# A diffusion-step kernel on one core: every fourth V row of the later latent tiles summed on VectorE

## What was changed

From the second latent tile on (places 128 to 511 of a layer), every fourth place (p % 4 = 3) gets no diagonal and no multiplication on TensorE. VectorE instead multiplies its V rows with the coefficient and adds them to a buffer acc_lat of that tile in SBUF, two places later in its own order (after the dot of place p + 2; the tile's first such place writes the buffer without adding). At the tile's end TensorE adds acc_lat to the PSUM pair with the identity as the stationary operand. The ring's buffer of such a place is freed by VectorE's counter s_vadd instead of s_pv. The buffers acc_lat take over SBUF of scores that are no longer needed.

```diff
--- before.py
+++ after.py
@@ -69,6 +69,7 @@
 DIAGS = 2
 ARAWS = 8
 LAG = 2 * GS
+ADD_EVERY, ADD_LAG = 4, 2
 EPS = 1e-6
 ROPE_THETA = 10000.0
 LOWEST = -3.0e38
@@ -258,6 +259,43 @@
 
 
 PAIR_PLAN = [pair_plan(l) for l in range(DEPTH)]
+
+
+def on_vector(p):
+
+    return p >= PICKS and p % ADD_EVERY == ADD_EVERY - 1
+
+
+def added_counts():
+
+    tensor, vector, after_tensor, after_vector = 0, 0, [], []
+    for l in range(DEPTH):
+        for p in range(NT[LAT] * PICKS):
+            if on_vector(p):
+                vector += 1
+            else:
+                tensor += 1
+            if p >= PICKS and p % PICKS == PICKS - 1:
+                tensor += 1
+            after_tensor.append(tensor)
+            after_vector.append(vector)
+    return after_tensor, after_vector
+
+
+ADDED_TENSOR, ADDED_VECTOR = added_counts()
+
+
+def diagonals():
+
+    counts, n = [], 0
+    for p in range(DEPTH * NT[LAT] * PICKS):
+        counts.append(n)
+        n += not on_vector(p % (NT[LAT] * PICKS))
+    return counts
+
+
+DIAGONAL = diagonals()
+DIAGONAL_PLACE = [p for p in range(DEPTH * NT[LAT] * PICKS) if not on_vector(p % (NT[LAT] * PICKS))]
 
 
 def pair_landings():
@@ -482,6 +520,7 @@
     peer.append(peer_area(LAT, e, q))
     assert q[0] <= area[CTX].end
     out_nat = [place(f"out_nat{t}", [P, D], at=[area[CTX].end + t * PH * 2 * P * 4]) for t in range(NT[LAT])]
+    acc_lat = [None] + [place(f"acc_lat{t}", [P, D], at=[area[CTX].end + (2 * t - 1) * PH * P * 4]) for t in range(1, NT[LAT])]
     peer[LAT].wts = place("wts_lat", [P, NT[LAT], PICKS], at=e)
     peer[LAT].idx = place("idx_lat", [P, NT[LAT], PICKS], U32, at=e)
     uv = [place(f"uvbuf{i}", [P, 2, D], at=e) for i in range(PAIRS)]
@@ -574,6 +613,7 @@
         s_dot = [sem("ctx_dots_done"), sem("lat_dots_done")]
         s_gel, s_diag = sem("gelu_done"), sem("diagonals_ready")
         s_pv = [sem("ctx_v_rows_added"), sem("lat_v_rows_added")]
+        s_vadd = sem("lat_v_rows_added_by_vector")
         s_on2 = sem("expert_out_copied")
         s_ot = [sem(f"expert_out_turned_of{s}") for s in range(2)]
         s_xu = [sem(f"tile_updated_of{s}") for s in range(2)]
@@ -763,7 +803,11 @@
                         hold(pool, s_qm, 2 * (2 * l + LAT + 1) * PH)
                     buffer, freed_by = PAIR_PLAN[l][p]
                     if freed_by is not None:
-                        hold(pool, s_pv[LAT], place_of(l, LAT) + freed_by + 1)
+                        freed = place_of(l, LAT) + freed_by
+                        if on_vector(freed_by):
+                            hold(pool, s_vadd, ADDED_VECTOR[freed])
+                        else:
+                            hold(pool, s_pv[LAT], ADDED_TENSOR[freed])
                     pool.indirect_dma_start(uv[buffer][:, :, :].rearrange("p a d -> p (a d)"), None, uv_rows, bass.IndirectOffsetOnAxis(
                         ap=peer[LAT].idx[:, p // PICKS, p % PICKS:p % PICKS + 1], axis=0)).then_inc(s_guv[buffer], 16)
 
@@ -1131,11 +1175,17 @@
                         pe.wait_ge(s_on2, tile_no(l, s, t))
                     buffer, _ = PAIR_PLAN[l][p]
                     pe.wait_ge(s_guv[buffer], PAIR_LANDED[l][p])
-                    pe.wait_ge(s_diag, p0 + p + 1)
-                    for q in range(2):
-                        last = mm(pair[1][:, q * 512:(q + 1) * 512], diag[p % DIAGS][:, :],
-                                  uv[buffer][:, 1, q * 512:(q + 1) * 512], p % PICKS == 0, p % PICKS == PICKS - 1)
-                    last.then_inc(s_pv[s], 1)
+                    if not on_vector(p):
+                        pe.wait_ge(s_diag, p0 + p + 1)
+                        for q in range(2):
+                            last = mm(pair[1][:, q * 512:(q + 1) * 512], diag[DIAGONAL[p0 + p] % DIAGS][:, :],
+                                      uv[buffer][:, 1, q * 512:(q + 1) * 512], p % PICKS == 0, t == 0 and p % PICKS == PICKS - 1)
+                        last.then_inc(s_pv[s], 1)
+                    if t >= 1 and p % PICKS == PICKS - 1:
+                        pe.wait_ge(s_vadd, ADDED_VECTOR[p0 + p])
+                        for q in range(2):
+                            last = mm(pair[1][:, q * 512:(q + 1) * 512], ident, acc_lat[t][:, q * 512:(q + 1) * 512], False, True)
+                        last.then_inc(s_pv[s], 1)
                     if p % PICKS in (3, 19) and t >= 1:
                         half = p % PICKS // 16
                         if half:
@@ -1398,7 +1448,7 @@
                 s, p0, places = LAT, place_of(l, LAT), NT[LAT] * PICKS
 
                 def sums_copied(t):
-                    act.wait_ge(s_pv[s], (tile_no(l, s, t) + 1) * PICKS)
+                    act.wait_ge(s_pv[s], ADDED_TENSOR[(tile_no(l, s, t) + 1) * PICKS - 1])
                     af(out_nat[t][:, :], pair[1][:, :], ACT.Copy).then_inc(s_on2, 1)
 
                 for p in range(places):
@@ -1409,13 +1459,17 @@
                     act.wait_ge(s_dot[s], p0 + p + 1)
                     af(gel_lat[:, c:c + 1], araw_lat[:, c:c + 1], ACT.Gelu_apprx_tanh)
                     act.drain()
-                    af(coef_lat[:, c:c + 1], gel_lat[:, c:c + 1], ACT.Copy, scale=peer[s].wts[:, t, w:w + 1])
+                    last = af(coef_lat[:, c:c + 1], gel_lat[:, c:c + 1], ACT.Copy, scale=peer[s].wts[:, t, w:w + 1])
+                    if on_vector(p):
+                        last.then_inc(s_diag, 1)
                     if w == 0 and t >= 1:
                         sums_copied(t - 1)
-                    act.drain()
-                    if p >= DIAGS:
-                        act.wait_ge(s_pv[s], p0 + p - DIAGS + 1)
-                    af(diag[p % DIAGS][:, :], ident, ACT.Copy, scale=coef_lat[:, c:c + 1]).then_inc(s_diag, 1)
+                    if not on_vector(p):
+                        act.drain()
+                        n = DIAGONAL[p0 + p]
+                        if n >= DIAGS:
+                            act.wait_ge(s_pv[s], ADDED_TENSOR[DIAGONAL_PLACE[n - DIAGS]])
+                        af(diag[n % DIAGS][:, :], ident, ACT.Copy, scale=coef_lat[:, c:c + 1]).then_inc(s_diag, 1)
                     if p in EXP_AFTER:
                         exps(l, s, EXP_AFTER[p])
                 yield lat_added(places - 1) + 3.0
@@ -1793,6 +1847,17 @@
                     yield ctx_place(l, PICKS + LAG) + 6.0 + 4.0 * half
                     update(l, s, 0, half)
 
+            def add_row(l, p):
+                t, c = p // PICKS, p % ARAWS
+                row, at = uv[PAIR_PLAN[l][p][0]][:, 1, :], acc_lat[t][:, :]
+                dve.wait_ge(s_diag, place_of(l, LAT) + p + 1)
+                if p % PICKS < ADD_EVERY:
+                    last = ts(at, row, coef_lat[:, c:c + 1], None, ALU.mult)
+                else:
+                    last = stt(at, row, coef_lat[:, c:c + 1], at, ALU.mult, ALU.add)
+                last.then_inc(s_vadd, 1)
+                dve.drain()
+
             def latent_sums(l):
                 s, places = LAT, NT[LAT] * PICKS
                 yield from choose(l, s, 0, clock(LAT_CHOOSE, LAT_CHOOSE_PACE))
@@ -1813,10 +1878,15 @@
                     if p >= ARAWS:
                         dve.wait_ge(s_diag, place_of(l, s) + p - ARAWS + 1)
                     dot(uv[buffer][:, 0, :], xnat0[:, :, :] if t == 0 else natural(s, t), araw_lat[:, p % ARAWS:p % ARAWS + 1], s_dot[s])
+                    if p >= ADD_LAG and on_vector(p - ADD_LAG):
+                        add_row(l, p - ADD_LAG)
                     while due is not None and (due <= lat_place(p + 0.5) or p + 1 in UNIT_AT[s]):
                         due = next(picking, None)
                     if t >= 1 and p % PICKS in (15, 27):
                         update(l, s, t - 1, p % PICKS // 16)
+                for p in range(places - ADD_LAG, places):
+                    if on_vector(p):
+                        add_row(l, p)
                 for half in range(2):
                     yield lat_added(places) + 2.0 + 4.0 * half
                     update(l, s, NT[s] - 1, half)
```

## The program it belongs to

```python
def block(args):
    xb, ib, wb = args
    a = jax.nn.gelu(jnp.einsum('nd,nhkd->nhk', xb, expert_u[ib]).astype(jnp.float32))
    coef = (wb * a).astype(xb.dtype)
    return jnp.einsum('nhk,nhkd->nd', coef, expert_v[ib])
```

## The kernel as it stood

| | before |
|---|---|
| median of 3 runs | 4702.42 us |
| profiled execution: its span | 4697.6 us |
| PE busy | 3877.9 us, 83% |
| VectorE (DVE) busy | 3065.3 us, 65% |
| ScalarE (ACT) busy | 1730.0 us, 37% |
| GpSimd (POOL) busy | 1971.9 us, 42% |
| DMA | 1585.54 MB, mean 338 GB/s |

### Its profile

One profiled execution on the slowest core, in us unless ns is written; L12 is line 12 of the kernel. 1 busy time (PEld: TensorE's weight loads), 2 busy tenths in 40 slices (PEclk: granted clock), 3 DMA queues, 4 the chain that ended last, 5 costly groups with the idle time before them and its releaser, 6 DMA issues.

```text
span 4697.6 us, 44029 instructions
## 1 busy us (share of the span) xinstructions
PE 3877.9 (83%) x11544; PEld 1869.1 (40%) x11544; DVE 3065.3 (65%) x6695; ACT 1730.0 (37%) x4320; POOL 1971.9 (42%) x1618
## 2 busy tenths in 40 slices
PE   5798779979988878888787689899997777777776
PEld 3675444434433333344352345444442222222222
DVE  8727888786576656655667767781456766666654
ACT  2433332313344444454334234231244333333333
POOL 0000556502344344433444434560245556555663
PEclk8799889989999999989999899899999999999999
DMA  8662879957999999999999766892599999999997
GB/s 311 222 210 97 298 277 389 355 205 286 375 410 394 384 384 398 397 397 386 408 392 384 264 232 227 314 375 85 229 366 405 414 421 421 417 412 413 421 413 310
DMA packets 278457, 1585.54 MB, mean 338 GB/s; under 512 B 31296, under 2 KB 38976, under 8 KB 130112
## 3 DMA queue, kind: packets, MB, share of 16 engines
q0 software_dynamic: 229344, 1394.71, 74.6%
q1 hardware_dynamic: 44256, 183.81, 10.5%
q10 hardware_dynamic: 4608, 4.20, 0.3%
HBM read 1577.87 MB, written 4.72 MB: 337 GB/s over the span
## 4 chain that ended last, share of the span: by engine, by line
PE 36%; DMA 25%; issue 9%; DVE 8%; POOL 6%; ACT 5%; DVEq 3%; ACTq 1%; POOLq 0%
PE pair L795 34%; DMA uvbuf<-in_expert_uv,idx_lat 18%; DMA uvbuf_slot<-in_expert_uv,idx_lat 4%; POOL uvbuf L767 4%; ACT L1175 2%; POOL uvbuf_slot L767 2%; DVE acc L1790 1%; DVE uvbuf L1741 1%; DMA uvbuf_low<-in_expert_uv,idx_lat 1%; PE pair L931 1%; ACT diag L1175 1%; DVE ubuf_ctx L1741 1%; DVEq L1784 1%; PE pair L936 1%; DMA vbuf_ctx<-in_expert_v,idx_ctx 1%
## 5 line engine op out<-in xcount | busy, mean ns | idle before, releaser
L795 PE MATMUL pair<-uvbuf,diag 128*128 128x512 f32 x3240 | 1580.3, 625 | 394.8 <-ACT diag L1175 393.4
L767 POOL DMA_INDIRECT uvbuf<-in_expert_uv,idx_lat x810 | 1046.6, 1292 | 1186.0 <-PE pair L795 890.2
L1741 DVE CUSTOM_DVE_ANT_0 uvbuf<-hT,uvbuf 128x1024 f32<-128x1024 f32 x593 | 725.2, 1224 | 592.3 <-DMA uvbuf<-in_expert_uv,idx_lat 580.7
L795 PEld LDWEIGHTS pair<-uvbuf,diag 128*128 128x128 f32 x3240 | 593.9, 197 | 1293.1 <-issue 1279.7
L1175 ACT ACTIVATE gel_lat<-araw_lat 128x1 f32<-128x1 f32 x1024 | 205.1, 200 | 1201.0 <-DVE araw_lat L1741 1197.9
L795 PE MATMUL pair<-hT,slot 128*128 128x512 f32 (+1 forms) x2048 | 575.9, 440 | 21.3 <-DVE hT L1474 15.6
L1175 ACT ACTIVATE diag<-cst,coef_lat 128x128 f32<-128x128 f32 x1024 | 411.2, 402 | 319.6 <-PE pair L795 260.9
L741 POOL DMA_INDIRECT ubuf_ctx<-in_expert_u,idx_ctx x256 | 294.4, 1150 | 487.2 <-DVE araw L1741 307.0
L1175 ACT ACT_TABLE_LOAD x322 | 413.1, 1283 | 45.8 <-DVE mT_lat L1638 15.3
L795 PEld LDWEIGHTS pair<-hT,slot 128*128 128x128 f32 x2048 | 317.4, 195 | 276.9 <-issue 266.4
L795 PE MATMUL pair<-uvbuf_slot,diag 128*128 128x512 f32 x656 | 318.4, 610 | 95.0 <-ACT diag L1175 94.9
(11 more groups left out here) (324 smaller groups left out, 3667.1 us busy)
## 6 DMA issues: line engine op xcount, KB each, us to landing
slot<-in_w_query SPq DMA_DIRECT2D x32, 1024.0 KB, 4.9
modw<-in_w_mod_turned POOLq DMA_DIRECT2D x28, 1024.0 KB, 5.7
slot<-in_w_qk SPq DMA_DIRECT2D x16, 1024.0 KB, 5.8
slot<-in_w_v SPq DMA_DIRECT2D x16, 1024.0 KB, 6.1
slot<-in_w_r SPq DMA_DIRECT2D x16, 1024.0 KB, 7.8
wraw<-in_w_zg SPq DMA_DIRECT2D x32, 512.0 KB, 6.6
wraw<-in_w_zf SPq DMA_DIRECT2D x32, 512.0 KB, 6.7
wraw<-in_w_gla_out SPq DMA_DIRECT2D x32, 512.0 KB, 6.7
```

The source lines that it names most:

```text
L767: pool.indirect_dma_start(uv[buffer][:, :, :].rearrange("p a d -> p (a d)"), None, uv_rows, bass.IndirectOffsetOnAxis(ap=peer[LAT].idx[:, ...
L795: return pe.matmul(out, lhsT, rhs, start=first, stop=last)
L1741: v.tensor_tensor_reduce(rows_of, x, rows_of, 1.0, 0.0, ALU.mult, ALU.add, result).then_inc(done, 1)
```

## Measured

New time over old: 1.0076, so slower.

The kernel with the change takes 4736.4 us (median); its ratio to the kernel before is 1.0076, with a 95% interval of 1.0060 to 1.0092: slower by about 0.8%, some 36 us. One of its four executions was slow (5838.55 us at a granted clock of 0.604); it counts in the median and is left out of the ratio. The profiled execution is the quickest one of the changed kernel, with a span of 4726.3 us, 28.7 us more than that of before.

A forecast was written before the change was run, and what follows sets the result against it. The prediction took the gathers (DMA) to set the pace: 4702 us before, + 10 for longer-held buffers, + 1 for the last tile's end, + 2 for first-layer tile ends, - 3 for TensorE's shorter queue = 4712 us, range 4684 to 4748.

The forecast's parts named there:

- Second layer unmoved: Second layer: DMA always busy (418 GB/s) with nine gathers, 23 us, in flight, so neither relief nor longer hold shows.
- Hold longer by 1 us a place: First layer's ring: vector places freed some 4 us later, gathers behind wait too; 1 us a place on average.
- The price of that hold: First layer: a third of a gather less in flight lowers the DMA share by about a hundredth, +10 us.
- VectorE's sums off the path: VectorE has room for 192 sums of 1.28 us, about 247 us, being busy 125 to 130 of 200 us; no cost.
- The relief of TensorE worth 3 us: A shorter queue on TensorE, relieved of 192 places, gives 3 us back.
- the other side: First layer: if TensorE's queue keeps buffers occupied, relief fills DMA gaps, about 4680 us; chance of any faster result 0.27.
- The end: Last tile's end: waits for one sum instead of a diagonal, +1 us.
- the ends of the first layer's tiles: First layer's tile ends: cost 1 or 2 us, entered in the sum as 2 us.

## Afterwards

### Why the prediction was right in direction and too small

The forecast was 4712 us, in a range of 4684 to 4748: 10 us for buffers that are held longer, 3 us for the ends of tiles, less 3 us for a relieved TensorE. The measured 4736.4 us lies in the range, but the loss is 36 us and not 10.

**The main cause.** The change makes a gather wait longer for its buffer. In the first layer six buffers go round among the places (a place is one gather of 128 experts' rows); the V rows of every fourth place are now summed after the dot two places later, and the buffers come free in order, so the gathers behind wait too. The time from a landing to the next gather into the same buffer rose from 7.57 to 8.60 us on average, the pace from 2.90 to 2.98 us a place, and the three changed tiles from 1111.6 to 1139.7 us: 28.2 of the 28.7 us by which the profiled executions differ. Putting the sum one place earlier in VectorE's order, and nothing else, brought this hold back to 7.75 us, the three tiles to 1113.6 us and the ratio of the time to that of the kernel before from 1.0076 to 1.0015. Adding only the sums and the wait to the kernel before, with TensorE's work untouched, gave 1.0082; the sums without the wait gave 1.0027.

**Second layer unmoved: right.** The forecast said that there, with nine gathers in flight, nothing would show. From the first dot to the last it took 1314.8 us before and 1312.3 us after, at 418 GB/s in the middle window of both.

**Hold longer by 1 us a place: right on average, not in its parts.** The forecast had some 4 us more for every fourth place, which gives its average of 1 us; 1.03 us was measured. But the buffers of the places that VectorE sums are held only 2.2 us longer, and most of the rest falls to the places right behind them, from 7.75 to 9.00 us. That the average came out even so was luck.

**The price of that hold: the step that failed.** The forecast priced this hold, a third of a buffer less in flight, at one hundredth of the DMA share, 10 us; it cost 28 us by the traces, and 26 us by the runs with and without the wait for the sums. A round of the six buffers is the hold plus the flight (from a gather's issue to its landing). The flight shrank by 0.59 us, from 9.93 to 9.34, and the other 0.44 us of the 1.03 lengthened the round: 0.44 / 6 = 0.07 us a place, 28 us over 384 places. The forecast was misled by the share of 0.96, which it read as nearly full. The share was 0.97 before and 0.97 after, while the rate fell from 395 to 385 GB/s. So here the share of busy time did not show the loss, and the bytes per second did; 395 GB/s stood 5% below the second layer's 418, more room than the share told. The Trainium skill, Perfetto Trace Analysis, section Identifying the Most-Contended Engine, says to judge DMA by the throughput against HBM's peak, since busy time over 16 engines misleads; this case agrees as to the share: 0.97 at 395 GB/s and at 385.

**VectorE's sums off the path: not quite.** The forecast gave VectorE's 1.28 us sums no price, since VectorE was busy 125 of 200 us. By themselves they cost 0.27% (0.15% to 0.38%). A sum delays the dot behind it (from landing to dot 0.28 us before and 0.86 us with only the sums added, for the places three behind a summed one), and the hold rises to 7.84 us. In that kernel's profiled execution the changed tiles account for 4.8 us of 10.6; 7.5 us had gone before the first changed place, which no edit touches, so how much of the 0.27% is that delay stays open.

**The relief of TensorE worth 3 us: open; the 20 us of the other side: not there.** With a multiplication of the same size put back on TensorE for each one taken from it, the ratio was 1.0073, against 1.0076 with TensorE relieved. The intervals, of some 0.16% (8 us) to either side, overlap almost entirely, so 3 us could not be seen in them. GpSimd's waits were put down to TensorE for 544.5 us before, and the strongest case for the other side was that TensorE's queue holds the buffers and its relief gives 4680 us. But a multiplication waits in turn for the landing, the dot and the diagonal. Where the hold was nearly the same, the ratio was 1.0015 (1.0006 to 1.0025) with TensorE relieved and the sum one place earlier (hold 7.75 us), and 1.0027 (1.0015 to 1.0038) with the sums merely added and TensorE not relieved (7.84 us): a few us of relief would fit, 20 us would not.

**The end: right, and small.** From the start of the last dot to ScalarE's copy it takes 5.3 us after (4695.26 to 4700.54) and 4.4 us before (4665.9 to 4670.3), 0.9 us more where 1 us was forecast. The 2 us forecast for the ends of the first layer's tiles lie within the 28.2 us and were not measured apart.

### What to carry to other kernels

Where a few buffers go round and come free in order, count the round: the pace is (hold + flight) / buffers, and work taken off an engine helps only if the buffer comes free sooner. A consumer that is placed later in its engine's order to spare it a wait can cost more than the wait: here one place (2.9 us) later for every fourth cost 0.6% of the time, and waiting for the coefficient instead cost VectorE 21.9 us of idle time, while all that was left of the loss was 0.15% (7 us). Read how full the DMA is from GB/s beside a stretch that is known to be full, not from the busy share.

### What the hardware showed that was not expected

- TensorE's granted clock fell with its work (each figure is a mean over time at 2.4 GHz and at 1.2 GHz, where a 128x512 multiplication took 592 and about 1193 ns): in the first layer's changed tiles from 0.94 to 0.88, in the second layer's 200 us windows from 0.99 or 1.00 to between 0.88 and 0.93. A multiplication at each freed place brought the first layer's back to 0.94. The time did not change with it (ratio 1.0073 against 1.0076): TensorE was busy for 805 of these tiles' 1140 us at the lower clock.
- The first sum of a tile, a TENSOR_SCALAR with one tensor operand, took 750 ns; the others, SCALAR_TENSOR_TENSOR with two tensor operands on the same 128x1024 float32, took 1281 ns. The Trainium skill, VectorE: DVE Perf Modes, section The perf-mode tier table, has float32 tensor_scalar in a doubled mode and tensor_tensor in the single one. It has no row for SCALAR_TENSOR_TENSOR; if that goes with tensor_tensor, the trace agrees in kind, with a factor of 1.7.
- GpSimd's issue of a gather in the second layer (3700 to 4600 us) had a median of 1779 ns before and 940 ns after. It was 1618 ns with only the sums added to the kernel before, 942 ns with the sums and the buffers' wait for them added, TensorE's work being as before, and 981 ns with the change's sum one place earlier. So it goes with the release of buffers by VectorE's sums, not with TensorE's work. The traces show what else it goes with: where VectorE did next to nothing in an issue's first 0.94 us, the issue took 0.94 us both before (26 issues) and after (34); where a dot was VectorE's main work then, it took 1.58 us on average before (290) and 1.23 us after (252). Why a dot makes an issue longer was not tried.
